# First-norm sums from the transposed input, values-first attention, and rotations on VectorE, in a hybrid decoder block

### Which function is being tuned?

```python
def rms_norm(x, g):
    return x * lax.rsqrt(jnp.mean(x * x, axis=-1, keepdims=True) + EPS) * g

h = rms_norm(x, g_mix)                        # x: 1 x 1024 x 1024, float32
proj = jnp.einsum('bsd,dn->bsn', h, w_in)     # w_in: 1024 x 6656
cb, cc, cx, q, k, v, gate_c, gate_a = jnp.split(proj, SPLIT_POINTS, axis=-1)
conv_y = cb * causal_depthwise_conv(cc * cx, conv_w)           # 3 taps
conv_out = conv_y @ w_conv_out
q, k = partial_rotary(q), partial_rotary(k)   # 16 of 64 columns of each head
# 16 query heads, 4 key heads, blocks of 128 queries against 256 keys,
# window of 128 keys, one sink logit for each head in the softmax
attn = sliding_window_sink_attention(q, k, v, sinks)
merged = sigmoid(gate_c) * conv_out + sigmoid(gate_a) * (attn @ w_attn_out)
x = x + merged @ w_o
h = rms_norm(x, g_ffn)
g_act, up = jnp.split(h @ w_gate_up, 2, axis=-1)               # 2 x 2816 columns
x = x + (silu(g_act) * up) @ w_down
return rms_norm(x, g_final)
```

### What was edited?

The sums of squares of the first norm are no longer taken from the tokens-first input: ScalarE squares the features-first input, GpSimd adds the eight tiles down to one in three steps, and two one-column matmuls against ones, in the middle of chunk cc0, add over the partitions. The load of x_prev is gone, and the load of x stands behind the chunk gc0. The gained input goes to tensors of its own. Rotation of keys and queries moves from GpSimd to VectorE, and the keys are no longer written twice, so that one set of four transposes turns them in place of two. The order of the query heads in the weights is another. The probabilities are divided by their sum before they are transposed; the values are the stationary operand of the second product, 128x64 against 256 moving columns, and the result comes out features first, so that the transposes of the attention, and its own pass over PSUM, are gone. The transposes of the probabilities move from between the chunks into the middle of them. The matmuls ahead of the first data go from 12 to 34.

```diff
-WARM_UP = 12
-
-
-TURNS = ["k0", "k1", "q0", "q1", "p0", "p1", "u0", "p2", "u1", "p3", "cb0",
-         "cb1", "attn0", "attn1", "merged0", "merged1", "x2_0", "x2_1"] + [f"act{p}" for p in range(PAIRS)]
+WARM_UP = 34
+
+
+TURNS = ["k", "q0", "q1", "p0", "u0", "p1", "p2", "u1", "p3", "cb0",
+         "cb1", "merged0", "merged1", "x2_0", "x2_1"] + [f"act{p}" for p in range(PAIRS)]
...
-        cb = x_prev
+        cb = sb("cb", [P, D])
...
-        attn = q
-        k_twice = sb("k_twice", [P, 2, N_KV, 2, HEAD])
-        k_t = sb("k_t", [P, N_KV, 2, P])
+        act_pair = sb("act_pair", [P, 2 * N])
+        k = act_pair[:, 0:N].rearrange("p (w g d) -> p w g d", w=2, g=N_KV)
+        keys = k
+        silu_pair = sb("silu_pair", [P, 2 * N])
+        k_t = silu_pair[:, 0:N].rearrange("p (c w k) -> p c w k", c=2, w=2)
...
+        h_g = q[:].rearrange("p (k t) -> p k t", t=P)
+        hp_g = u[:].rearrange("p (k t) -> p k t", t=P)
+        token_squares = [cb[:], u_t[:].rearrange("p k t -> p (k t)")[:, 0:D]]
...
+        def attn_t(half):
+
+            return sum_ps[:, cols(half)].rearrange("p (t q) -> p t q", t=4)
 
...
             load_weights(1)
             sp.dma_start(table[:], table_d).then_inc(table_loaded, 16)
-            sp.dma_start(x[:], x_own_d).then_inc(x_loaded, 16)
-            sp.dma_start(x_prev[:], x_prev_d).then_inc(prev_loaded, 16)
             for i in range(2, CHUNKS):
                 load_weights(i)
+                if i == AT["gc0"]:
+                    sp.dma_start(x[:], x_own_d).then_inc(x_loaded, 16)
                 if i == AT["wo0"]:
...
-            for half in range(2):
-                rope_queries(half, 2 + half)
+            G.memset(ones[:], 1.0).then_inc(ones_ready, 1)
+            for which in range(2):
+                pool.wait_ge(first_squared, which + 1)
+                for n, width in enumerate((N, N // 2, N // 4)):
+                    if n:
+                        pool.wait_ge(square_sums, 3 * which + n)
+                    s = token_squares[which]
+                    G.tensor_tensor(s[:, 0:width], s[:, 0:width], s[:, width:2 * width], ALU.add
...
+            def sum_squares():
+                pe.wait_ge(ones_ready, 1)
+                pe.wait_ge(square_sums, 6)
+                for which in range(2):
+                    last = nc.tensor.matmul(wide_ps[:, which:which + 1], token_squares[which][:, 0:P], ones[:],
+                                            start=True, stop=True)
+                last.then_inc(mean_ready, 1)
+
+            k8("cc0", [own_bank("cc0"), halo_bank(0, (halo_ready, 2))], between=sum_squares)
 
             pe.wait_ge(table_loaded, 16)
...
+                pe.wait_ge(rope_step, 8)
                 pe.wait_ge(first_table_loaded, 16)
-                for half in range(2):
-                    turn(f"k{half}", [k_twice[:, own, g, :, :].rearrange("p a d -> p (a d)")
-                                      for g in (2 * half, 2 * half + 1) for own in range(2)])
+                turn("k", [k[:, own, 2 * c:2 * c + 2, :].rearrange("p g d -> p (g d)")
+                           for c in range(2) for own in range(2)])
 
...
-                pe.wait_ge(k_t_ready, half + 1)
+                if half:
+                    pe.wait_ge(k_t_ready, 1)
...
-                for t in range(GROUP):
-                    slot = t % 2 * 2 + t // 2
-                    rows = slice(t % 2 * HEAD, (t % 2 + 1) * HEAD)
-                    last = nc.tensor.matmul(wide_ps[:, slot * 2 * P:(slot + 1) * 2 * P],
-                                            q_t[rows, (g * GROUP + t) // 2, :],
-                                            k_t[rows, g, :, :].rearrange("p a k -> p (a k)"), start=True, stop=True)
+                for j in range(2):
+                    for odd in range(2):
+                        slot = 2 * odd + j
+                        rows = slice(odd * HEAD, (odd + 1) * HEAD)
+                        last = nc.tensor.matmul(wide_ps[:, slot * 2 * P:(slot + 1) * 2 * P],
+                                                q_t[rows, 2 * g + j, :],
+                                                k_t[rows, g // 2, :, :].rearrange("p a k -> p (a k)"),
+                                                start=True, stop=True)
                 last.then_inc(scores_done, 1)
 
             def turn_probs(g, free):
-                pe.wait_ge(exp_done, 5 * g + 4)
+                pe.wait_ge(probs_scaled, g + 1)
                 pe.wait_ge(*free)
                 turn(f"p{g}", [scores[g % 2][:, t, :] for t in range(GROUP)])
 
             def weigh_values(g):
                 pe.wait_ge(pt_ready, 2 * g + 2)
-                if g % 2:
-
-                    pe.wait_ge(attn_ready, g)
-                else:
+                if g % 2 == 0:
 
                     pe.wait_ge(*((halo_read, 4) if g == 0 else (halo_u, 2)))
-                for t in range(GROUP):
-                    out = sum_ps[:, (g * GROUP + t) * HEAD:(g * GROUP + t + 1) * HEAD]
-                    for own, pt in ((0, pt_prev), (1, pt_cur)):
-                        last = nc.tensor.matmul(out, pt[g % 2][:, t, :], v[:, own, g * HEAD:(g + 1) * HEAD],
+                for own, pt in ((0, pt_prev), (1, pt_cur)):
+                    for odd in range(2):
+                        kv_head = g // 2 * 2 + odd
+                        last = nc.tensor.matmul(sum_ps[odd * HEAD:(odd + 1) * HEAD, 2 * g * P:2 * (g + 1) * P],
+                                                v[:, own, kv_head * HEAD:(kv_head + 1) * HEAD],
+                                                pt[g % 2][:, 2 * odd:2 * odd + 2, :].rearrange("p t q -> p (t q)"),
                                                 start=(own == 0), stop=(own == 1))
...
             k8("cc1", [own_bank("cc1"), halo_bank(2)], between=lambda: score(0))
             turn_queries(1)
             score(1)
-            turn_probs(0, (q_t_ready, 1))
             pe.wait_ge(q_read, 2)
-            k8("cx1", [own_bank("cx1"), halo_bank(3, (halo_u, 1))])
+            k8("cx1", [own_bank("cx1"), halo_bank(3, (halo_u, 1))], between=lambda: turn_probs(0, (q_t_ready, 1)))
             score(2)
-            turn_probs(1, (q_t_ready, 2))
-            turn_u(0, (pt_ready, 2))
+            turn_u(0, (q_t_ready, 2))
             pe.wait_ge(cc_read, 2)
-            own_k8("cb0", between=lambda: turn_halo(1))
+
+            def halo_and_probs():
+                turn_halo(1)
+                turn_probs(1, (pt_ready, 2))
+
+            own_k8("cb0", between=halo_and_probs)
             score(3)
             weigh_values(0)
-            turn_probs(2, (pt_ready, 4))
             pe.wait_ge(u_ready, 2)
-            own_k8("cb1")
+            own_k8("cb1", between=lambda: turn_probs(2, (u_t_ready, 5)))
             weigh_values(1)
-            turn_u(1, (u_t_ready, 5))
-            turn_probs(3, (pt_ready, 6))
+            turn_u(1, (pt_ready, 4))
             pe.wait_ge(cb_read, 1)
-            own_k8("gc0")
+            own_k8("gc0", between=lambda: turn_probs(3, (pt_ready, 6)))
...
 
-            def turn_attention():
-                for half in range(2):
-                    pe.wait_ge(attn_ready, 2 * half + 2)
-
-                    pe.wait_ge(y_ready, half + 1)
-                    turn(f"attn{half}", quarters(attn, half))
...
+                copy(tiles(b_hi, half), tiles(hp_g, half), split_hi)
+
+            def square_first(which, t):
+                nc.scalar.activation(token_squares[which], t[:].rearrange("p k t -> p (k t)"), ACT.Square
+                                     ).then_inc(first_squared, 1)
 
             split_h(0)
-            split_high(0, 0, 2)
+            split_high(0, 0, 1)
             split_h(1)
-            split_high(0, 2)
+            square_first(0, h_f)
+            split_high(0, 1)
             split_prev(0)
             split_prev(1)
+            square_first(1, hp_f)
...
             split_high(1, 4)
-            act.wait_ge(x_loaded, 16)
-            nc.scalar.activation(first_square_out[:], x[:], ACT.Square, accum_out=ssq[:, 0:1]).then_inc(squared, 1)
-            act.wait_ge(prev_loaded, 16)
-            act.wait_ge(squared, 1)
-            nc.scalar.activation(first_square_out[:], x_prev[:], ACT.Square, accum_out=ssq[:, 1:2]).then_inc(squared, 1)
-            act.wait_ge(squared, 2)
+            act.wait_ge(mean_ready, 1)
             act.wait_ge(rms_ready, 1)
-            nc.scalar.activation(rms[:, 0:2], ssq[:, 0:2], ACT.Sqrt, scale=1.0 / D, bias=eps[:]).then_inc(rms_ready, 1)
+            nc.scalar.activation(rms[:, 0:2], wide_ps[:, 0:2], ACT.Sqrt, scale=1.0 / D, bias=eps[:]).then_inc(rms_ready, 1)
 
...
+                copy(k[:, own, :, :], kv_ps[own][:, 0:KV].rearrange("p (g d) -> p g d", d=HEAD), kv_read, scale)
                 copy(v[:, own, :], kv_ps[own][:, KV:2 * KV], kv_read, scale)
             split_high(2)
...
-                act.wait_ge(turned, TURN[f"k{half}"])
```

(145 more changed lines are left out.)

7 lines of the change are left out of this document (1 added, 6 removed).

### Where does the old version spend its time?

One profiled execution on the slowest core, in us unless ns is written; L12 is line 12 of the kernel. 1 busy time (PEld: TensorE's weight loads), 2 busy tenths in 40 slices (PEclk: granted clock), 3 DMA queues, 4 the chain that ended last, 5 costly groups with the idle time before them and its releaser, 6 DMA issues.

```text
span 267.5 us, 3147 instructions; the slowest of 8 cores (261.7 to 267.5 us)
## 1 busy us (share of the span) xinstructions
PE 250.5 (94%) x1160; PEld 202.4 (76%) x1160; DVE 215.7 (81%) x208; ACT 184.8 (69%) x200; POOL 15.0 (6%) x22
## 2 busy tenths in 40 slices
PE   6399989997999999999999999999999999999990
PEld 4278668775777888888888887788888888887780
DVE  3492546887657899999889987999999988889874
ACT  3354676967994986844987667698958577676913
POOL 0000070058100000000000000000000000000000
PEclk9669999997999999999999999999999999999997
DMA  5999999999973865577899999999999999999702
GB/s 109 257 359 311 310 326 343 348 331 345 345 282 153 314 240 184 228 300 307 278 300 338 328 345 333 349 344 344 343 343 333 354 331 330 327 326 332 230 0 80
DMA packets 13119, 78.12 MB, mean 292 GB/s; under 512 B 1456, under 2 KB 1712, under 8 KB 4400
## 3 DMA queue, kind: packets, MB, share of 16 engines
q1 hardware_dynamic: 12816, 77.59, 86.0%
q10 hardware_dynamic: 288, 0.34, 0.4%
HBM read 77.39 MB, written 0.52 MB: 291 GB/s over the span
## 4 chain that ended last, share of the span: by engine, by line
PE 74%; DMA 14%; ACT 3%; DVE 3%; POOL 2%; issue 2%; SPq 0%; DVEq 0%; ACTq 0%
PE proj_ps L362 36%; DMA w_raw<-in_w_stream 14%; PE sum_ps L382 10%; PE wide_ps L362 8%; PE sum_ps L362 8%; PE turn_ps L420 4%; PE wide_ps L382 4%; PE sum_ps L498 3%; ACT w_hi L646 2%; DVE w_lo L884 2%; PE wide_ps L477 2%; POOL q L314 1%; POOL rope_a L308 1%; DVE x L1174 0%; DVE k_twice L1154 0%
## 5 line engine op out<-in xcount | busy, mean ns | idle before, releaser
L884 DVE TENSOR_TENSOR w_lo<-w_raw,w_hi 128x2048 fp32r<-128x2048 f32 (+2 forms) x82 | 161.6, 2001 | 22.9 <-ACT w_hi L646 22.4
L646 ACT ACTIVATE w_hi<-w_raw 128x2048 fp32r<-128x2048 f32 (+1 forms) x80 | 135.2, 1719 | 37.6 <-DMA w_raw<-in_w_stream 32.8
L362 PE MATMUL proj_ps<-w_hi,a_hi 128*128 128x512 f32 x160 | 44.9, 403 | 1.0 <-ACT w_hi L646 1.0
L362 PE MATMUL proj_ps<-w_lo,a_hi 128*128 128x512 f32 x160 | 43.7, 395 | 0.6 <-DVE w_lo L884 0.6
L362 PE MATMUL proj_ps<-w_hi,a_lo 128*128 128x512 f32 x160 | 43.9, 397 | 0.0
L362 PEld LDWEIGHTS proj_ps<-w_lo,a_hi 128*128 128x128 f32 x160 | 30.1, 190 | 8.4 <-DVE w_lo L884 2.1
L362 PEld LDWEIGHTS proj_ps<-w_hi,a_lo 128*128 128x128 f32 x160 | 30.5, 191 | 6.9 <-DVE a_lo L896 0.2
L362 PEld LDWEIGHTS proj_ps<-w_hi,a_hi 128*128 128x128 f32 x160 | 29.0, 189 | 6.8 <-ACT w_hi L646 1.1
L382 PE MATMUL sum_ps<-w_hi,b_hi 128*128 128x512 f32 x44 | 17.2, 391 | 0.0
L382 PE MATMUL sum_ps<-w_hi,b_lo 128*128 128x512 f32 x44 | 17.1, 389 | 0.0
L382 PE MATMUL sum_ps<-w_lo,b_hi 128*128 128x512 f32 x44 | 12.2, 389 | 0.0
(11 more groups left out here) (159 smaller groups left out, 303.3 us busy)
## 6 DMA issues: line engine op xcount, KB each, us to landing
w_raw<-in_w_stream SPq DMA_DIRECT2D x68, 1024.0 KB, 14.5
w_raw<-in_w_stream SPq DMA_DIRECT2D x12, 256.0 KB, 9.7
h_f<-in_xt_own SPq DMA_DIRECT2D x2, 256.0 KB, 5.6
hp_f<-in_xt_prev SPq DMA_DIRECT2D x2, 256.0 KB, 9.0
x<-in_x_own SPq DMA_DIRECT2D x1, 512.0 KB, 18.1
x_prev<-in_x_prev SPq DMA_DIRECT2D x1, 512.0 KB, 19.2
u_t<-in_g_final SPq DMA_DIRECT2D x1, 512.0 KB, 12.2
out_tokens<-x SPq DMA_DIRECT2D x1, 256.0 KB, 2.5
```

Of the source, the lines that this page charges most:

```text
L362: last = nc.tensor.matmul(out, st[:, k, :], weights[meets_low][:, cols(k)], start=(k == 0 and j == 0), stop=(k == KT - 1 and j == len(pass ...
L646: nc.scalar.activation(w_hi[i % HI_SLOTS][:, part], w_raw[i % RAW_SLOTS][:, part], ACT.Copy).then_inc(w_hi_ready, step)
L884: V.tensor_tensor(lo, raw, hi.bitcast(F32), ALU.subtract).then_inc(w_lo_ready, end - first)
```

### How fast was the old version?

| | |
|---|---|
| time, median of 3 runs | 272.7 us (270.1, 295.92, 272.7) |
| profiled execution, its own time | 269.31 us |
| its span on the slowest core (core 2) | 267.5 us; all cores 261.7 to 267.5 us |
| TensorE busy | 250.5 us (94%) |
| VectorE busy | 215.7 us (81%) |
| ScalarE busy | 184.8 us (69%) |
| GpSimd busy | 15.0 us (6%), 22 instructions |
| bytes moved by DMA | 78.12 MB, mean 292 GB/s |
| share of TensorE in the chain that ended last | 74% |
| share of the weight DMA in that chain | 14% |

### What was expected?

Weights were taken to bound the kernel until about 62 us, then TensorE, with VectorE nearly full, to 132 us. Of 10 us removed, half was taken as lost to VectorE, leaving 5 to 6: 266 us against 272.7, between 259 and 273.

### Faster or slower?

Run time went up by 1.9%.

The changed kernel is slower: 1.0187 times the time of the kernel before, with an interval of 1.0105 to 1.0269, so whether it is slower by more than 2% this measurement leaves open. Its profiled execution took 276.31 us, with a span of 274.5 us on the slowest core, against 269.31 and 267.5 us. Executions in which the cores of one die showed a lower clock, and took longer, are left out of the ratio. Measured again, beside later runs, the changed kernel took 274.56 us against 267.29 us, a ratio of 1.0276 (1.0221 to 1.0331).

What follows compares the result with a forecast made beforehand.

Steps and rivals of the forecast that it cites:

- a sum of 10 us taken away: Whole path: earlier weights 3 us, TensorE's gap 1.76, clock 1.7, products with the values 3, attention transposes 0.87.
- rotations counted as load alone: On VectorE: the rotations moved there were estimated at 3.5 us of added work.
- the other side: ScalarE squares, three GpSimd additions, TensorE wait in cc0, VectorE's new work ahead of low parts: 275 us; slower by over 2%: 0.08.
- The weights 3 us earlier: Before about 62 us: two tokens-first loads of 0.5 MB leave the path ahead of the early weights, about 3 us.
- The gap behind the queries' rotation, and the clock: TensorE between 60 and 70 us: a 1.76 us gap removed, and 1.7 us more from the clock if it stays full.
- The product with the values, estimated at 1.0 us for 1.73 us: In the attention: 4 wide matmuls in place of 16, 1.0 us for 1.73 us, 3 us over four groups.
- Half of the sum lost to VectorE: Between 90 and 130 us: 4.5 us more on VectorE, without room, loses half the sum; 5 to 6 us remain.
- The later DMA "returns nothing": Later transfers, which start when chunks are done, move forward with TensorE and give no time back.

### Why was the prediction wrong?

It said 266 us, faster than the 272.7 us before, by a sum of 10 us taken away and half of it lost to VectorE. The kernel became 1.9% slower (interval 1.1 to 2.7%), and 2.8% when measured again. The main cause is the place of the keys' rotation in VectorE's program: it stands behind five half chunks of low parts of the weights, so the keys are rotated 15 us after they are read (11.5 us in which VectorE is busy with them, 3.5 us in which it waits for ScalarE's high parts), and TensorE stands still for 10.5 us on the slowest core, 7.7 to 10.5 us on all eight, at half the clock when it resumes. With these eight instructions moved ahead of the low parts and nothing else changed, the kernel took 263.48 us against 266.74 us for the kernel before on the same chip; with the rotation alone moved to VectorE in the kernel before, it took 279.83 us.

- **The step that failed: rotations counted as load alone.** The prediction added the rotations to VectorE as 3.5 us of busy time, and put the price of their place at nothing. The size was right, 3.7 us. What it left out is what stands ahead of them. In the kernel before, GpSimd had nothing else to do and rotated the first keys at 34.47 us, as soon as they were read. In the changed kernel the rotation starts at 47.63 us, when the fifth half chunk of low parts ends, and ScalarE starts the high parts of the last two only at 40.26 and 43.43 us. The diff and the old trace held this. The rows of the kernel before at that place are below: TensorE turned the keys at 40.34 us, and VectorE was then at the second of the five half chunks; it started the third at 43.10 us. The sentence on the other side named VectorE's new work ahead of its low parts, and the norm sums; the fault was the reverse, VectorE's new work behind its low parts.

```profile
40.34 1.03 PE L420 MATMUL turn_ps<-first_table,k_twice 128*128 128x128 f32 x8
...
43.10 2.29 DVE L884 TENSOR_TENSOR w_lo<-w_raw,w_hi 128x2048 fp32r<-128x2048 f32 x1 [0.87 <-ACT w_hi L646]
...
44.66 1.92 ACT L646 ACTIVATE w_hi<-w_raw 128x2048 fp32r<-128x2048 f32 x1 [1.67 <-DMA w_raw<-in_w_stream]
```

- **The weights 3 us earlier.** Right in size: the high part of the second half of chunk 3 starts at 37.3 us in the median of the eight cores, against 40.4 us before (40.26 against 44.66 us on the two slowest). Its worth was mis-sized. The chain of waits was read on one core, where the first queries are turned at 61.76 us, while the median of the eight is 56.6 us. With the keys rotated first the median is 56.1 us, so of the 3 us TensorE had about 0.5 us there, as far as traces taken apart from each other can tell. In the changed kernel they went into the standstill.
- **The gap behind the queries' rotation, and the clock.** Right: TensorE was busy 10.00 us between 60 and 70 us, for 8.24 us before, at a clock of 1.00 for 0.83. On four other cores of the kernel before the larger gap in this part was a wait for the first probabilities (1.7 to 3.0 us), and that one is gone too. But the clock lost more elsewhere: it fell to 0.50 in the standstill, and the twelve matmuls after it took 5.00 us for 2.75 us, the four transposes 1.11 us for 0.44 us, together 2.9 us on top of the wait.
- **The product with the values, estimated at 1.0 us for 1.73 us.** It took 1.01 us. The "16 matmuls" of the prediction are records of the trace, two for each of eight calls; the four wide calls of the change are eight records. The Trainium skill, TensorEngine Tiling (Array Packing), section When to Use Tiling, advises this form: "RHS free dimension is 64 → swap + 2× column tiling". The trace agrees that it gains, a factor of 1.7, where section Theoretical Speedup of that page gives up to 2. Over four groups that is 2.9 us, but only 1.2 us of it arrive: from the first of these products to the last TensorE takes 24.2 us for 25.4 us before, on every core. The rest goes into a wait of 1.2 us for the divided probabilities and, about 0.6 us, into the transposes and projections between the products.
- **Half of the sum lost to VectorE.** The total of the other parts, which the prediction had at 5 to 6 us, measures 3.3 us (1.25%, interval 0.9 to 1.6%) with the keys' rotation moved ahead of the low parts. VectorE's share in the loss is smaller than said: with the four divisions left out, 2.8 us of work, the stretch of the products took 22.9 us for 24.2 us, so they cost 1.3 us there, and the whole kernel gained about 1.7 us. Where the rest of the 10 us went is not shown for each term: the new norm sums and the longer warm-up (34 matmuls for 12), for which the prediction has no term, were not taken alone.
- **The way to the other side: three additions on GpSimd and a wait in chunk cc0.** GpSimd's two rows of three additions took 3.29 and 4.58 us and were done at 27.00 us; TensorE came to their matmuls at 27.95 us and did not wait for them.
- **The later DMA "returns nothing".** Not contradicted. The changed kernel was 6.2 us behind at chunk ga0 (127.20 us for 121.03 us) and 7.0 us at the end. Long DMA stretches stand in the chain of waits of the changed kernel (16.27 us from 154.85 us) and with the keys rotated first (15.72 us from 141.96 us, 21.82 us from 217.54 us). No run took the transfers alone, so what they cost is not shown.

### What carries over to other kernels?

When work moves to another engine, price its place in that engine's program as well as its duration: find when the instructions ahead of it there can be done, from their own durations (here 11.5 of 15 us) and from what they wait for, and compare that time with the time at which its input is ready and its reader wants it. A short operation that feeds the critical engine must not stand behind long ones that are needed later; if it must share their engine, put it where the old trace shows that engine idle ahead of them (here 3.5 us at 33 us). A standstill of TensorE costs its length and then the lower clock behind it, here 2.9 us; the transfers that came late behind it cost nothing more here.

### What did the runs show of the hardware that I had not expected?

GpSimd is much slower beside VectorE's subtractions than alone. In the kernel before, the rotations and the second copy of the keys on GpSimd, and VectorE beside the last copy:

```profile
35.65 0.40 POOL L326 COPY k_twice<-k_twice 128x256 f32<-128x256 f32 x1
...
37.17 2.34 POOL L326 COPY k_twice<-k_twice 128x256 f32<-128x256 f32 x1
...
36.95 2.30 DVE L884 TENSOR_TENSOR w_lo<-w_raw,w_hi 128x2048 fp32r<-128x2048 f32 x1 [3.50 <-ACT w_hi L646]
```

The same copy took 0.40 us alone and 2.34 us when it met a subtraction that had started 0.22 us earlier, and it ended just after that one. The queries' rotation shows it too: the first multiplication took 2.03 us and the last addition 2.56 us beside subtractions before the change. With the rotation put back on GpSimd in the changed kernel they met VectorE for less of their time:

```profile
53.03 0.80 POOL L327 TENSOR_TENSOR rope_a<-q,table 128x128 f32<-128x128 f32 x1 [19.24 <-ACT q L648]
...
54.45 0.47 POOL L333 TENSOR_TENSOR q<-rope_a,rope_b 128x128 f32<-128x128 f32 x1
```

That is most of the reason why the queries cost no wait there: their rotation took 1.9 us, for 5.2 us before. The rest is that it began 4.5 us ahead of TensorE's need (53.03 us for 57.51 us), for 3.1 us in the kernel before. The Trainium skill, SBUF — State Buffer, section Who interferes with whom, says that a VectorE instruction with two inputs in SBUF contends with a GpSimd instruction that reads SBUF, that the ports they share are an exclusive lock, and that the order of issue decides which of them is blocked. The trace agrees: the subtraction has two inputs in SBUF, kept its 2.30 us, and the copy, which came second, ended 0.26 us after it. So a GpSimd duration read from a trace holds only for what VectorE did beside it, and the 2.56 us that I took as GpSimd's own speed was mostly VectorE's subtraction: the same addition took 0.47 us with no subtraction beside it.
